# Neighbourhood attention in pairs of heads, score products alternating between row halves, output evictions on VectorE

### Which function is being tuned?

```python
def neighbourhood_attention(q, k, v, rpb):     # window of 8 rows x 16 columns
    ...
    def one_row(r):
        ...
        s = jnp.einsum('bhnqd,bhanjd->bhnqaj', q_row, k_blk).astype(jnp.float32) * scale
        bias = jnp.take(rpb_c, dr_idx, axis=1).transpose(0, 2, 3, 1, 4)
        s = jnp.where(valid[:, :, None, :], s + bias, -jnp.inf)
        p = jax.nn.softmax(s.reshape(B, H, ncb, NA_QB, kh * NA_KB), axis=-1).reshape(s.shape)
        o = jnp.einsum('bhnqaj,bhanjd->bhnqd', p.astype(v.dtype), v_blk)
        return o.reshape(B, H, GRID_W, dh)
```

### What does the change do?

The units are taken two at a time. On TensorE a pair is: bias of both units; the score products of both, chunk by chunk, first head then second head; the value products of the two units before; and, as before, a transposition every four units. ScalarE takes the two exponentials one after the other, and no longer copies the transposed outputs: VectorE does, one group of four late. Each of the five interleaved projections is now followed by a pair instead of a unit. The buffers and the banks are those of before.

```diff
-        mix_order = mix_order[:3] + [x for u, p in enumerate(mix_order[3:]) for x in (p, ("u", u))]
-        mix_order += [("u", u) for u in range(5, NU)]
+        mix_order = mix_order[:3] + [x for k, p in enumerate(mix_order[3:]) for x in (p, ("u", 2 * k))]
+        mix_order += [("u", u) for u in range(10, NU, 2)]
@@ TensorE
-            def scores(u):
-                hb, h, j = na_heads[u]
-                po = (h % 2) * 64
+            def bias(u):
+                _, h, j = na_heads[u]
                 chunks, _, moff = _na_offsets(j)
                 n = len(chunks) * 128
-                bk = na_scores(u)
-                pe.wait_ge(a_nae, 48 if u >= 8 else 1 + max(na_group(tb, r) for tb in range(chunks[-1] // 4 + 1) for r in range(12)))
-                pe.wait_ge(a_nae, 40)
+                pe.wait_ge(a_nae, 48 if u >= 8 else 40)
                 pe.wait_ge(a_pT, u - 1 if u < 11 else u - 2)
                 pe.wait_ge(g_bias, 5 * (h + 1))
                 for c0 in range(0, n, 512):
                     c1 = min(n, c0 + 512)
-                    pe.go(e.matmul(out=bk[:, c0:c1], lhsT=identb, rhs=Bh[h % 4][:, moff + c0:moff + c1], start=True,
+                    pe.go(e.matmul(out=na_scores(u)[:, c0:c1], lhsT=identb, rhs=Bh[h % 4][:, moff + c0:moff + c1], start=True,
                                    stop=False))
+
+            def scores(u0):
+
+                hb, _, j = na_heads[u0]
+                chunks = _na_offsets(j)[0]
+                pe.wait_ge(a_nae, 48 if u0 >= 8 else 1 + max(na_group(tb, r) for tb in range(chunks[-1] // 4 + 1) for r in range(12)))
                 for ci, c in enumerate(chunks):
-                    pe.go(e.matmul(out=bk[:, ci * 128:(ci + 1) * 128],
-                                   lhsT=kT[po:po + 64, hb, c * 128:(c + 1) * 128],
-                                   rhs=qT[po:po + 64, hb, j * 128:(j + 1) * 128], start=False, stop=(ci >= 3)),
-                          p_sc if ci == len(chunks) - 1 else None)
+                    for u in (u0, u0 + 1):
+                        po = (na_heads[u][1] % 2) * 64
+                        pe.go(e.matmul(out=na_scores(u)[:, ci * 128:(ci + 1) * 128],
+                                       lhsT=kT[po:po + 64, hb, c * 128:(c + 1) * 128],
+                                       rhs=qT[po:po + 64, hb, j * 128:(j + 1) * 128], start=False, stop=(ci >= 3)),
+                              p_sc if ci == len(chunks) - 1 else None)
@@
-                pe.wait_ge(a_yna, u // 4 - 1)
+                pe.wait_ge(v_yna, u // 4 - 1)
@@
-            def unit(u):
+            def pair(u):
                 if u < NU:
+                    bias(u)
+                    bias(u + 1)
                     scores(u)
                 if 2 <= u < NU + 2:
                     weighted(u - 2)
+                    weighted(u - 1)
                 if u >= 6 and u % 4 == 2:
                     y_T((u - 6) // 4)
@@ ScalarE
-                u = x[1]
-                n = len(_na_offsets(na_heads[u][2])[0])
-                act.wait_ge(p_sc, u + 1)
-                act.wait_ge(p_av, u - 2)
-                copy(pT[u % 3][:, 0:n * 128], na_scores(u)[:, 0:n * 128], a_pT, func=AF.Exp)
-                if u >= 7 and u % 4 == 3:
-                    y_evict((u - 7) // 4)
-            y_evict(31)
+                for u in (x[1], x[1] + 1):
+                    n = len(_na_offsets(na_heads[u][2])[0])
+                    act.wait_ge(p_sc, u + 1)
+                    act.wait_ge(p_av, u - 2)
+                    copy(pT[u % 3][:, 0:n * 128], na_scores(u)[:, 0:n * 128], a_pT, func=AF.Exp)
@@ VectorE
+            def y_evict(b):
+                hb, _, j = na_heads[4 * b]
+                dve.wait_ge(p_yna, b + 1)
+                dve.go(e.tensor_copy(out=y_naT[:, hb, j * 128:(j + 2) * 128], in_=bank(6 + b % 2).bitcast(BF16)[:, 768:1024]),
+                       v_yna)
+
             for b in range(32):
+                if b >= 1:
+                    y_evict(b - 1)
                 av = bank(6 + b % 2)[:, 0:264].rearrange("p (u d) -> p u d", u=4)
                 dve.wait_ge(p_av, 4 * b + 4)
...
+            y_evict(31)
```

More of the change, by code:

```diff
@@ L349, in build_program @@
         p_sc, a_pT, p_av = (sem(n) for n in ("p_sc", "a_pT", "p_av"))
-        v_rcn, v_yst, p_yna, a_yna = (sem(n) for n in ("v_rcn", "v_yst", "p_yna", "a_yna"))
+        v_rcn, v_yst, p_yna, v_yna = (sem(n) for n in ("v_rcn", "v_yst", "p_yna", "v_yna"))
         d_whs, d_whv = [sem(f"d_whs{i}") for i in range(4)], sem("d_whv")
@@ L629, in pool_program @@
             pool.wait_ge(p_yna, 32)
-            pool.wait_ge(a_yna, 32)
+            pool.wait_ge(v_yna, 32)
             pool.wait_ge(v_yst, 32)
@@ L812, in pe_program @@
                 else:
[L813 to L817, removed]
+                    pair(x[1])
+            for u in range(NU, NU + 4, 2):
+                pair(u)
+            pe.wait_ge(v_yna, 32)
             def hg_proj(kind, h, n):
@@ L1137, in act_program @@
                     na_evict(x[1], x[2])
[L1139 to L1142, removed]
             for x in mix_order:
@@ L1424, in dve_program @@
                    rcn[b % 2].unsqueeze(2).to_broadcast([128, 4, 64]), ALU.mult, v_yst)
-            dve.wait_ge(a_yna, 32)
+            y_evict(31)
+            dve.wait_ge(v_yna, 32)
             dve.wait_ge(a_lb, 1)
```

### What did one profiled run look like?

The page is one execution under the profiler, slowest core; times in us unless marked ns, Lnnn a source line. Parts: engine busy times, 40 slices in busy tenths (PEclk is TensorE's granted clock), DMA queues, the critical chain, the costliest instruction groups (busy, mean ns, idle before and its releaser), DMA issues.

```text
span 1328.9 us, 19359 instructions; the slowest of 8 cores (1321.8 to 1328.9 us)
## 1 busy us (share of the span) xinstructions
PE 1255.1 (94%) x7744; PEld 623.8 (47%) x7744; DVE 757.2 (57%) x1227; ACT 564.2 (42%) x1008; POOL 265.2 (20%) x253
## 2 busy tenths in 40 slices
PE   5999999788989689899999999999999999999997
PEld 2445555445454354444444444444444444444443
DVE  6760111377878742544444446997446647464588
ACT  3556777648585634722222224771321120213232
POOL 0006340041514330034444432000000000000000
PEclk9999999999989889899999999999999999999999
DMA  9701030002020430853443316516052212310022
GB/s 200 225 1 56 30 51 17 1 16 33 2 32 9 81 87 2 145 132 71 80 81 75 68 64 164 138 27 101 0 94 34 32 32 35 60 33 0 32 111 111
DMA packets 43374, 85.18 MB, mean 64 GB/s; under 512 B 2706, under 2 KB 25618, under 8 KB 42260
## 3 DMA queue, kind: packets, MB, share of 16 engines
q0 software_dynamic: 30480, 39.85, 19.9%
q1 hardware_dynamic: 12804, 44.09, 9.9%
HBM read 110.67 MB, written 13.11 MB: 93 GB/s over the span
## 4 chain that ended last, share of the span: by engine, by line
PE 80%; DVE 8%; ACT 7%; DMA 3%; issue 2%; POOL 1%; SPq 0%; DVEq 0%; ACTq 0%; POOLq 0%
PE pp L1080 17%; PE pp L1091 16%; PE pp L1041 13%; PE pp L1046 6%; PE pp L859 5%; PE pp L778 4%; PE pp L747 3%; ACT big L1101 3%; PE pp L1063 3%; PE pp L775 2%; PE pp L790 2%; PE pp L856 2%; ACT big L1195 2%; PE pp L751 2%; DVE big L1378 2%
## 5 line engine op out<-in xcount | busy, mean ns | idle before, releaser
L1101 ACT ACTIVATE big<-pp 128x512 f32<-128x512 f32 (+5 forms) x614 | 387.4, 652 | 660.8 <-PE pp L1080 264.9
L1378 DVE TENSOR_TENSOR big<-pp,big 128x512 f32<-128x512 f32 (+2 forms) x496 | 322.0, 655 | 315.3 <-PE pp L1046 134.5
L1080 PE MATMUL pp<-big 128*128 128x512 bf16 x1024 | 224.0, 379 | 0.3 <-ACT big L1101 0.3
L1091 PE MATMUL pp<-big 128*128 128x512 bf16 x1024 | 222.5, 379 | 0.0
L1041 PE MATMUL pp<-big 128*128 128x512 bf16 x768 | 182.8, 381 | 1.2 <-ACT big L1101 1.2
L1091 PEld LDWEIGHTS pp<-big 128*128 128x128 bf16 x1024 | 100.2, 98 | 120.9
L1080 PEld LDWEIGHTS pp<-big 128*128 128x128 bf16 x1024 | 99.7, 98 | 118.4 <-ACT big L1101 0.5
L859 PE MATMUL pp<-big 128*128 128x512 bf16 x512 | 122.0, 389 | 7.7 <-ACT big L1101 7.7
L1041 PEld LDWEIGHTS pp<-big 128*128 128x128 bf16 x768 | 75.3, 98 | 92.4 <-issue 2.5
L1046 PE MATMUL pp<-big 128*128 128x512 bf16 x384 | 98.9, 380 | 0.0
L655 POOL TENSOR_TENSOR big<-big 128x512 bf16<-128x512 f32 (+1 forms) x64 | 71.2, 1135 | 73.9 <-DVE big L1475 73.7
(11 more groups left out here) (114 smaller groups left out, 1258.1 us busy)
## 6 DMA issues: line engine op xcount, KB each, us to landing
big<-x SPq DMA_DIRECT2D x32, 512.0 KB, 10.6
big<-w_ff POOLq DMA_DIRECT2D x16, 1024.0 KB, 9.3
y<-big SPq DMA_DIRECT2D x25, 512.0 KB, 2.6
big<-w_mg POOLq DMA_DIRECT2D x8, 768.0 KB, 7.8
big<-y SPq DMA_DIRECT2D x9, 512.0 KB, 16.4
big<-w_hgs POOLq DMA_DIRECT2D x16, 256.0 KB, 4.2
big<-nab SPq DMA_DIRECT2D x8, 448.0 KB, 3.4
big<-w_na POOLq DMA_DIRECT2D x3, 1024.0 KB, 13.8
```

Source lines behind the costliest of these rows:

```text
L1080: pe.go(e.matmul(out=bk, lhsT=w1[g % 2][:, kc, fb * 128:(fb + 1) * 128], rhs=x1T[:, kc, tb * 512:(tb + 1) * 512], start=(kc == 0), stop=(k ...
L1091: pe.go(e.matmul(out=bk, lhsT=hT[g_ % 3][:, fb, i * 128:(i + 1) * 128], rhs=w2[g_ % 3][:, fb, hf * 512:(hf + 1) * 512], start=(g_ == g and ...
L1101: act.go(e.activation(out=out, in_=in_, func=func, scale=scale), s)
L1378: dve.go(e.tensor_tensor(out=out, in0=in0, in1=in1, op=op), s)
```

### How fast was the old version?

| | |
|---|---|
| time, median of 3 runs | 1331.23 us (1329.99 to 1332.93) |
| profiled execution | 1329.92 us, its slowest core's span 1328.9 us |
| spans of the 8 cores | 1321.8 to 1328.9 us |
| PE busy over the span | 1255.1 us (94%) |
| DVE, ACT, POOL busy | 757.2 (57%), 564.2 (42%), 265.2 us (20%) |
| attention stage | about 107 to 234 us of the span |
| 180 to 200 us: PE, PEld, DVE, ACT busy | 20.00, 12.22, 3.04, 15.59 us, granted clock 1.00 |

### What did the forecast say?

TensorE was taken to bound the attention stage before, a loop through ScalarE after. Pairs give 15 us, start and drain take 2, leaving 13, taken as 12 for core spread: 1319 us predicted, range 1312 to 1329.

### What happened to the run time?

The edit saved 0.83% of the run time.

The kernel takes 1320.86 us (median of 4 runs, 1316.65 to 1321.42) against 1332.08 us before (4 runs): a ratio of 0.9917, 95% interval 0.9898 to 0.9936, so 11 us faster (9 to 14 by the interval), with 1319 forecast.

What follows compares the result with a forecast made beforehand.

Steps and rivals of the forecast that it cites:

- TensorE set the pace before: Attention stage before the change: TensorE takes 0.91 us per five-chunk unit, and ScalarE, idle 0.21 us before its exponential, waits for it.
- A passage costs 0.10 us: TensorE, attention stage: each switch between 128-row and 64-row products costs some 0.10 us; halving them saves 0.20 us per pair.
- The halves run together and take 0.24 us more off TensorE's work: TensorE, attention scores: ten products on alternating row halves, if these run together, need about 0.3 us instead of 0.54.
- A loop through ScalarE takes over at 1.67 us: Attention pairs: second bias waits for the previous pair's first exponential; exponential, bias, scores and hand-over then take 1.67 us per pair.
- The 15 us that the pairs were to give: Attention stage: 0.24 us saved per pair against 1.91 before, over 64 pairs 15 us.
- The evictions' move gives nothing of its own: Output evictions leaving ScalarE: no gain of their own, since ScalarE isn't the limit.
- Start and drain give back 2 us: Attention stage's ends: first pair's wait for GpSimd costs about 1.5 us more, the last pair's drain 0.5 us.
- The 1 us that the forecast took off for the spread of the cores: Whole kernel: the summed gain of 13 us was taken as 12, since cores spread.
- The strongest way to the other side: Attention scores: if the halves don't run together, the loop grows to 1.9 us, no gain per pair, kernel slower at 1334 us.

### Why was the prediction right, and what its steps measured?

The main cause: issuing the two biases together and then all scores saves two of four passages of TensorE between 128-row and 64-row products in each pair of units, and a passage costs 0.10 us. With the passages put back the pair took 1.93 us on TensorE and the attention stage 127.8 us (129.3 to 129.7 where the clock fell), the gain gone; with two passages but all ten score products on one half of the rows, 1.72 us and 118 us. The change has 116.3 us (117.9 where the clock fell), the kernel before 128.4. The two experiments ran once each, and are judged by the stage on the cores whose clock stayed up.

- **TensorE set the pace before: right, with one piece missed.** With single units and only the output evictions moved to VectorE the stage was 2.1 us shorter (126.3 us). TensorE's transposition, every four units, stood behind VectorE's reciprocal and multiplication, whose distance fell from 0.29 to 0.22 us; over 31 groups that is the whole 2.1 us, and nothing is left for ScalarE's load.
- **A passage costs 0.10 us: right.** Two cost 0.21 us (1.93 less 1.72). The Trainium skill's page "TensorEngine Tiling (Array Packing)", section Key Properties, says that a change of the tiling mode drains the engine; the trace agrees, as each passage costs 0.10 us.
- **The halves run together and take 0.24 us more off TensorE's work: they do, but it was worth little.** Ten products took 0.45 us in turns and 0.73 us on one half. The same section of that page lets tiles load and multiply in parallel, and the trace agrees. Taking the overlap away altogether, in the order that keeps the loop short, cost about 2 us of stage, because the loop hid the rest. Turns were not needed for the overlap: head by head, on two halves, the products took 0.52 us, with the same stage of 116.3 us.
- **A loop through ScalarE takes over at 1.67 us: right.** This is the loop in which the second bias of a pair waits for the exponential of the first unit of the pair before. The pair took 1.68 us. In the trace it is 0.70 of exponential, 0.06 of hand-over, 0.37 from second bias to scores, 0.55 from first score product to the next exponential. An eviction put on ScalarE inside this loop cost 0.28 us each time, 8.5 us of stage, and behind the second exponential nothing. The 15 us that the pairs were to give came too: 12.1 us of stage on the cores whose clock stayed up, and 2.7 us lost at start and drain.
- **The evictions' move gives nothing of its own: right for pairs** (a ratio to the kernel before of 0.9911 with them on ScalarE, 0.9917 with them on VectorE), and 2.1 us off for single units.
- **Start and drain give back 2 us: too small, most of all on six of eight cores.** TensorE idled 2.50 us before the second head's bias where it had idled 0.35, so 2.15 us more against a forecast of 1.5, and the drain, from the last score product to the next stage, took 3.6 instead of 3.1 us, the 0.5 forecast. What the sum left out is the clock: after that idling it was granted at 0.57 to 0.77 in the window from 110 to 114 us on six cores, and a projection of eight products took 2.9 to 3.6 us instead of 1.9. Those cores' stages were 117.6 to 118.0 us against 116.2 and 116.4, about 1.6 us more. With the first pair one projection later TensorE idled 0.78 us, the clock stayed at 1.00 on all cores, and the stage, its later start counted in, was 2.0 us shorter than on the two cores and 3.6 us shorter than on the six. The 1 us that the forecast took off for the spread of the cores had no row behind it; that it covered part of these losses is luck.
- **The strongest way to the other side, 1334 us if the halves don't run together: the price was right for one order only.** With all score products on one half and in turns the pair took 1.91 us and the kernel 1332.99; head by head, with the same products, 1318.82 (one run each; the kernel before beside them took 1328.54). What makes it slow is not that the halves don't overlap but that the first unit's last product then comes ninth in a row and the loop grows by four products.

### What carries over to other kernels?

When TensorE alternates between products over 128 and over 64 rows, count the passages: grouping all of one kind saved more of the stage here (127.8 to 118.0 us) than running the halves together did after it (118.0 to 116.3). After the saving, look for the loop that now closes through the other engines: here an eviction of 0.28 us cost in full inside it and nothing beside it, and how early ScalarE got its first operand was worth 12 us of stage with the same products on TensorE. And when a group grows from one unit to two, its first instance waits for the inputs of both: starting it one projection later, behind other work of TensorE, gave 2.0 to 3.6 us here.

### What did the runs show of the hardware?

- Score products on the second half of the rows overlap those on the first even if five of one half are issued ahead of five of the other: 0.52 us for ten, against 0.45 in turns and 0.73 on one half.
- A short idle time of TensorE lowered its clock on some cores and not on others: after 2.50 us of waiting, with busy work before, a projection of eight products of 512 columns took 2.9 to 3.6 us on six cores (on one of them the weight loads stand at 112.22, 112.65, 113.08 us, 0.43 us apart, the pace of 1.2 GHz) and 1.9 us, the pace of 2.4 GHz, on two. In the other kernels that idled 2.2 to 2.5 us there, two to four of the eight cores kept the full clock; after 0.78 us all eight did. The Trainium skill's page "TensorE: Matmul & The Clock Gate", section "Part 1: The HAM clock gate (the "warmup" mystery)", says that the throttled clock is the default and activity releases it; the trace agrees: on the six cores the granted clock rose from 0.57 to 0.77 at 110 to 114 us to 0.80 to 1.00 at 114 to 118 us, while TensorE was busy.
- One dropped wait instruction may be what brought VectorE's dependent pair of instructions from 0.29 to 0.22 us apart. The distance is measured, the reason is only read from the code.
